# Layer C on blocks of 64 rows: the diagonal and the near levels of a decayed attention in wider tiles

## The edit

The constant NEAR goes from 32 to 64 and FAR from 5 to 6. The diagonal is computed on two blocks of 64 rows instead of four of 32 (16 matmuls of 64 columns for 32 of 32). Each near level has 16 matmuls of 32 columns with weights 64 wide, for 32 of 16 columns with weights 32 wide. Level 5 (width 32) joins the near levels: its matmuls still have 32 columns, its result goes through a predicated copy on VectorE, and ScalarE's copy of it falls away. Level 6 is 8 matmuls with weights 64 wide, for 16 with weights 32 wide. The predicated copies take 256 elements a partition, for 128, and there are six for a group, for five. ScalarE copies the near tiles in two blocks of 64 rows, one step later, for four of 32. The mask and identity tables grow by 144 columns (72 KB in all), and the near tiles of the groups lie in the two halves of `normed`.

```diff
--- before.py
+++ after.py
@@ -27,7 +27,7 @@
 ROPE_THETA, ROT = 500000.0, 16
 LEVELS = [1, 2, 4, 8, 16, 32, 64]
 NEG = -1.0e30
-NEAR, FAR = 32, 5
+NEAR, FAR = 64, 6
 HB = 64
 PK = 2
 PIECE = PK * NC
@@ -65,7 +65,7 @@
     at = 0
     for name, n in [("causal_neg", P), ("cos", ST * ROT // 2), ("sin", ST * ROT // 2), ("upper", P),
                     ("after", P), ("sb_neg", P), ("neg_ones", P), ("ones", P), ("sb_bias", P), ("stack", 16),
-                    ("levels", HB * (len(LEVELS) - 1)), ("ident64", HB), ("near", 16 * FAR), ("near_ident", NEAR)]:
+                    ("levels", HB * (len(LEVELS) - 1)), ("ident64", HB), ("near", NEAR // 2 * FAR), ("near_ident", NEAR)]:
         CONST[name] = (at, n)
         at += n
     return at
@@ -102,7 +102,7 @@
     ang = np.arange(S, dtype=np.float32)[:, None] * inv.astype(np.float32)[None, :]
     for name, f in (("cos", np.cos), ("sin", np.sin)):
         put(name, f(ang).astype(np.float32).reshape(ST, P, half).transpose(1, 0, 2).reshape(P, -1))
-    near, c = np.arange(P)[:, None] % NEAR, np.arange(16)[None, :]
+    near, c = np.arange(P)[:, None] % NEAR, np.arange(NEAR // 2)[None, :]
     put("near", np.concatenate([(near // (2 * n) == c // n) & (near // n % 2 == 0) for n in LEVELS[:FAR]], 1))
     put("near_ident", near == np.arange(NEAR)[None, :])
     return t
@@ -3345,7 +3345,6 @@
         whole[n] = scr[:, at:at + 2048 // n]
     ci, cg = view(big, 0, ST, D), view(big, 2048, ST, D)
     att, att1 = view(big, 4096, 16, P), view(big, 6144, 8, P)
-    near_att = normed[:, 0, NC:D].rearrange("p (j n) -> p j n", n=NEAR)
     c_sq = [view(scr, 4096 + g * 1024, ST, 4, P) for g in range(2)]
     GB = 1024
 
@@ -3510,7 +3509,7 @@
         return att[:, 8 * g:8 * g + 8, :]
 
     def group_near(g):
-        return near_att[:, 8 * g:8 * g + 8, :]
+        return normed[:, g, NC:D].rearrange("p (j n) -> p j n", n=NEAR)
 
     def pe_c_diag(g):
         pe.wait_ge(act, "C.silu", g)
@@ -3544,7 +3543,7 @@
             at = GB * g + P * j
             if n < NEAR:
                 for lo in range(0, P, NEAR):
-                    last = mm(psum[lo:lo + NEAR, b, 16 * j:16 * j + 16].rearrange("p (b n) -> p b n", n=n),
+                    last = mm(psum[lo:lo + NEAR, b, HB * j // 2:HB * (j + 1) // 2].rearrange("p (b n) -> p b n", n=n),
                               kd_f[:, at + lo:at + lo + NEAR],
                               qd[:, at + lo:at + lo + NEAR].rearrange("p (b two n) -> p b two n", two=2, n=n)[:, :, 1, :],
                               loose=True)
@@ -3558,7 +3557,7 @@
     def pe_c_across(g):
 
         i = len(LEVELS)
-        pe.wait_ge(act, "C.kept", i - 2, g)
+        pe.wait_ge(dve, "C.kept", i - 2, g)
         pe.wait_ge(dve, "C.right", i, g)
         pe.wait_ge(dve, "C.left", i, g)
         for j in range(4):
@@ -3598,9 +3597,9 @@
         else:
             dve.wait_ge(dve, "C.diag", g)
         dst = group_near(g).rearrange("p j (b two n) -> p j b two n", two=2, n=n)[:, :, :, 1, :]
-        mask = c_("near", 16 * i, 16 * (i + 1)).rearrange("p (b n) -> p b n", n=n)
-        src = psum[:, c_bank(i, g), 0:128].rearrange("p (j b n) -> p j b n", j=8, n=n)
-        dve.q.copy_predicated(dst, mask.bitcast(I32).unsqueeze(1).broadcast_to([P, 8, 16 // n, n]), src).then_inc(
+        mask = c_("near", HB // 2 * i, HB // 2 * (i + 1)).rearrange("p (b n) -> p b n", n=n)
+        src = psum[:, c_bank(i, g), 0:S].rearrange("p (j b n) -> p j b n", j=8, n=n)
+        dve.q.copy_predicated(dst, mask.bitcast(I32).unsqueeze(1).broadcast_to([P, 8, HB // 2 // n, n]), src).then_inc(
             dve.done, dve.mark("C.kept", i, g))
 
     def act_c_near(g):
@@ -3734,11 +3733,8 @@
                 act.q.preload_act_table_set("silu_and_others")
             elif s == 16:
                 act.q.preload_act_table_set("natural_log_exp_and_others")
-            elif s in (19, 24):
-                g = s // 24
-                act_c_near(g)
-                act_c_kept(FAR, g)
             if s in (20, 25):
+                act_c_near(s // 25)
                 act_c_kept(LAST, s // 25)
             elif s in (21, 26):
                 act_c_att1(s // 26)
@@ -3800,9 +3796,9 @@
                 dve_c_k(s // 4 - 1)
             elif s in (6, 10):
                 dve_c_gate(s // 4 - 1)
-            if 14 <= s <= 18:
+            if 14 <= s <= 19:
                 dve_c_kept(s - 14, 0)
-            if 19 <= s <= 23:
+            if 19 <= s <= 24:
                 dve_c_kept(s - 19, 1)
             if s in (20, 24):
                 dve_token_half("C", s // 4 - 1, c_dst(s // 4 - 1), s // 4 % 2 ^ 1, "n10")
```

## What the kernel has to compute

```python
G = jnp.cumsum(to_chunks(log_f, L), -2)
...
diff = G_[..., :, None, :] - G_[..., None, :, :]
pair_decay = jnp.exp(jnp.where(incl, diff, -jnp.inf))
attn = jnp.einsum("bhld,bhlsd,bhsd->bhls", q_, pair_decay, k_)
o = jnp.einsum("bhld,bhdv->bhlv", qd_, state) + jnp.einsum("bhls,bhsv->bhlv", attn, v_)
state = gl_[..., :, None] * state + jnp.einsum("bhld,bhlv->bhdv", kd_, v_)
```

## Where the time went without the edit

| | before |
|---|---|
| median of three runs | 943.03 us |
| profiled execution | 943.11 us, span 941.4 us |
| PE busy | 933.1 us (99%), 6974 matmul records |
| DVE (VectorE) busy | 757.2 us (80%) |
| ACT (ScalarE) busy | 622.8 us (66%) |
| chain that ended last | PE 89%, DVE 5%, ACT 5%, DMA 1% |
| granted clock of TensorE | 0.999 of full speed |

### One profiled run, no edit

One profiled execution on the slowest core, in us unless ns is written; L12 is line 12 of the kernel. 1 busy time (PEld: TensorE's weight loads), 2 busy tenths in 40 slices (PEclk: granted clock), 3 DMA queues, 4 the chain that ended last, 5 costly groups with the idle time before them and its releaser, 6 DMA issues.

```text
span 941.4 us, 17163 instructions
## 1 busy us (share of the span) xinstructions
PE 933.1 (99%) x6974; PEld 813.2 (86%) x6974; DVE 757.2 (80%) x1215; ACT 622.8 (66%) x1045; POOL 15.5 (2%) x28
## 2 busy tenths in 40 slices
PE   9999999999999999999999999999999999999997
PEld 7878879988889987889888888899888898888886
DVE  5787778556867998787999888877976789988885
ACT  6566776447767766578776666777456777666664
POOL 0000000000000000000000000004000000000000
PEclk9999999999999999999999999999999999999999
DMA  8635454643253433254566555545544536665551
GB/s 309 247 112 151 141 177 146 220 150 114 90 179 122 167 107 125 91 188 149 183 233 210 192 191 180 198 135 157 161 135 157 202 132 204 227 201 185 194 199 48
DMA packets 44654, 157.80 MB, mean 168 GB/s; under 512 B 4896, under 2 KB 6432, under 8 KB 44576
## 3 DMA queue, kind: packets, MB, share of 16 engines
q1 hardware_dynamic: 43568, 154.02, 49.3%
q0 software_dynamic: 576, 2.10, 0.6%
q10 hardware_dynamic: 432, 0.59, 0.2%
HBM read 155.65 MB, written 1.05 MB: 166 GB/s over the span
## 4 chain that ended last, share of the span: by engine, by line
PE 89%; DVE 5%; ACT 5%; DMA 1%; issue 0%; SPq 0%; ACTq 0%; DVEq 0%
PE psum L429 86%; PE psum L438 3%; ACT w_hi L394 1%; DVE w_lo L407 1%; ACT scr L3142 1%; DVE scr L3152 1%; DMA x_res<-in_x 1%; ACT normed L570 0%; ACT w_early L394 0%; DVE scr L3460 0%; ACT u_both L2964 0%; DVE scr L3134 0%; DVE scr L3128 0%; ACT L3252 0%; DVE scr L2298 0%
## 5 line engine op out<-in xcount | busy, mean ns | idle before, releaser
L407 DVE TENSOR_TENSOR w_lo<-raw,w_hi 128x1024 fp32r<-128x1024 f32 x241 | 290.9, 1219 | 41.8 <-ACT w_hi L394 41.4
L394 ACT ACTIVATE w_hi<-raw 128x1024 fp32r<-128x1024 f32 x241 | 249.6, 1052 | 40.9 <-PE psum L429 33.0
L429 PE MATMUL psum<-w_hi,u_hi 128*128 128x512 f32 x336 | 135.2, 403 | 0.2 <-DVE u_lo L655 0.2
L429 PE MATMUL psum<-w_hi,u_lo 128*128 128x512 f32 x336 | 131.0, 391 | 0.0
L429 PE MATMUL psum<-u_both,w_hi 128*128 128x512 f32 (+1 forms) x544 | 125.6, 378 | 0.3 <-ACT w_hi L394 0.3
L429 PEld LDWEIGHTS psum<-u_both,w_hi 128*128 128x128 f32 x544 | 97.6, 188 | 20.2 <-ACT w_hi L394 2.0
L429 PE MATMUL psum<-w_lo,u_hi 128*128 128x512 f32 x336 | 103.9, 390 | 0.0
L429 PE MATMUL psum<-u_hi,w_hi 128*128 128x256 f32 x320 | 81.6, 287 | 0.0
L429 PE MATMUL psum<-u_lo,w_hi 128*128 128x256 f32 x320 | 80.0, 283 | 0.0
L429 PEld LDWEIGHTS psum<-w_hi,u_hi 128*128 128x128 f32 x336 | 63.0, 188 | 14.4 <-issue 2.1
L429 PEld LDWEIGHTS psum<-w_lo,u_hi 128*128 128x128 f32 x336 | 63.0, 188 | 14.1 <-DVE w_lo L407 0.3
(11 more groups left out here) (335 smaller groups left out, 1590.8 us busy)
## 6 DMA issues: line engine op xcount, KB each, us to landing
raw<-in_pieces SPq DMA_DIRECT2D x287, 512.0 KB, 3.7
post_gain<-in_norm_gains POOLq DMA_DIRECT2D x4, 512.0 KB, 3.9
x_res<-in_x SPq DMA_DIRECT2D x4, 256.0 KB, 5.4
const<-in_table SPq DMA_DIRECT2D x1, 672.0 KB, 4.9
out_x<-x_res SPq DMA_DIRECT2D x1, 512.0 KB, 2.6
cols<-in_cols SPq DMA_DIRECT2D x1, 384.0 KB, 5.3
raw<-in_pieces ACTq DMA_DIRECT2D x1, 256.0 KB, 4.6
raw<-in_pieces SPq DMA_DIRECT2D x1, 256.0 KB, 4.4
```

Source lines behind the costliest of these rows:

```text
L394: act.q.activation(w_hi[slot[i]][:, :], raw[i % RAW][:, :], ACT.Copy).then_inc(act.done, act.mark("hi", i))
L407: dve.q.tensor_tensor(w_lo[slot[i]][:, :], raw[i % RAW][:, :], w_hi[slot[i]][:, :].bitcast(F32), ALU.subtract).then_inc(dve.done, dve.mark ...
L429: return pe.q.matmul(o, lhs, rhs, start=start, stop=stop, **kw)
```

## Expected

TensorE was taken to set the pace, so only PE time counted: near levels -0.2 to -1.6 us, diagonal +0.6, the rest nothing. Net most likely -0.4, giving 942.6 us, range 940.6 to 944.6.

## On the chip

The kernel now needs 0.53% more time.

| | before | after |
|---|---|---|
| median | 943.18 us | 948.3 us (947.95 to 948.38) |
| ratio, 95% interval | | 1.0053 [1.0043, 1.0063] |
| span of the profiled execution | 941.4 us | 946.5 us |
| matmul records on PE | 6974 | 6558 |
| granted clock of TensorE | 0.999 | 1.000 |

What follows compares the result with a forecast made beforehand.

Steps and rivals of the forecast that it cites:

- the price of a near level: Ten near levels, 32 records of 32 columns on two blocks: 0.48 to 0.62 us against 0.64, saving 0.2 to 1.6.
- Level 5 keeps its shape: Level 5, 32 records of 32 columns at 0.59 us, or 0.48 to the next block, was taken to stay unchanged.
- The diagonal: The diagonal becomes 32 records of 64 columns, about 0.9 us against 0.6: +0.6 us for both groups.
- Level 6: The last level has half the records but one block at a time: about no change.
- The way to the other side: TensorE's cost goes by loaded width, each near level takes about 0.9 us, the kernel about 946; slower given 0.13.
- the copies have slack: VectorE's twelve copies of 256 elements for ten of 128, and ScalarE's fewer copies, have slack: nothing counted.
- The growth of the table: The larger table adds some 74 KB, expected to hide behind PE.

## Looking back

### Why the prediction was wrong

It forecast 942.6 us, a small change at most; the kernel came out at 948.3, 5.1 us slower.

**The main cause.** A matmul record takes its block of TensorE's columns nearly twice as long with weights 64 wide as with weights 32 wide, and blocks work side by side. With the matmuls of a near level (one of those that the change packs into blocks of 64 rows for 32) put in order block by block, records of one block started 58 to 59 ns apart at 64 weight columns and 31 to 32 ns apart at 32. The change halved the records of a near level, 64 to 32, but also the blocks, four to two. So each block still gets 16 records, and each of them takes longer: as an estimate 16 times 58 is 0.93 us and 16 times 32 is 0.51. Measured to the start of the next weights, a near level took 1.05 us after the change, for 0.66 before. When the matmuls of the diagonal and the levels alone went back to 32 rows, with all the larger tiles and copies kept, the kernel took 943.98 us: 4.3 of the 5.1 us were gone.

**The sum, with the measured terms.** Starts of the weight loads in the two traces give: ten near levels, 1.05 for 0.66 us each, +3.9; level 5, 0.93 for 0.47 (676.09 to 676.56) in one group and 1.05 for 0.63 in the other, +0.9; the diagonal of the second group, 0.93 for 0.57, +0.4. That is +5.2 us, and the spans differ by 5.1.

**The step that failed: the price of a near level.** It said that 32 records of 32 columns on two blocks would cost "0.48 to 0.62 us against 0.64", taken from level 5. That level had the same moved columns and the same number of records, but weights of 32. The estimate left out the one size that the change doubled, and read the rows as if only moved columns and neighbours counted. This reading is refuted from both sides: with half of the queries moved and weights still 64 wide, the kernel stayed at 948.17 us; with half of the keys as weights and all 32 columns moved it fell to 944.21 us, and there a level did take 0.63 us. None of the rows that the price was read from has weights 64 wide.

**"Level 5 keeps its shape" was wrong** for the same cause. Its moved columns stayed at 32, but its weights went from 32 to 64 wide, and it rose by 0.4 to 0.5 us in each group.

**The diagonal was right in the second group, from a row of another shape.** About 0.9 us for 0.6 was forecast, from level 6, which moved 64 columns through weights 32 wide. It is 0.93 for 0.57. The diagonal now has 64 of both, and 64 columns on either side cost about the same here. In the first group it cost nothing: TensorE waits behind it for the scaled queries anyway, with 0.61 us idle before the first level in the kernel before and 0.25 us after.

**Level 6** went as forecast, about no change: in the second group 1.07 us (708.36 to 709.43) for 1.01, half the records with weights twice as wide, one block at a time.

**The way to the other side was named but priced low in chance.** It said that TensorE pays for the loaded width since only two wide blocks fit side by side, with about 946 us. That is what the runs show; it was given 0.13. Its time took 28 ns a record where the trace has 33 from start to start, and it left level 5 at its old price.

**That the copies have slack held only in the changed kernel.** There TensorE's slower levels give VectorE the time: the keys of the level at 673.97 us were ready at 672.62. With the matmuls back in blocks of 32, they were ready at 672.78 for a level that started at 672.89. TensorE waits for the keys of two levels there (0.46 and 0.54 us idle where 0.35 is the rule), and 0.8 us stay lost, though that ratio's interval just includes 1. Doing each copy twice in the kernel before cost 1.2 us, with waits for keys at the same two levels. In both profiles these waits are only part of the lost time (some 0.3 and 0.6 us); the rest are stops of TensorE whose cause is open. The growth of the table showed no effect ahead of layer C: the first level starts at 657.73 us in the changed kernel and at 657.78 before.

### What to carry to other kernels

When small matmuls are packed into blocks of TensorE's columns, a count of instructions is not a price. Multiply the time that one record takes its block by the number of records on each block. Here that time was 32 ns where weight and moved columns were at most 32, and 56 to 59 ns where either was 64. To the start of full-width weights, a level took 0.1 to 0.2 us more than this product, where no stop lay in it. When you take a price from a neighbouring row, check that all three sizes match, weight columns, moved columns and blocks, and ask of a row that matches in two what the third does. Order the matmuls so that neighbours lie in different blocks, and spread those that leave blocks idle.

### What the runs showed of the hardware that was not expected

The order of the independent matmuls within a level is worth 0.7 us at weights of 64 columns (16 matmuls, 1.05 to 1.77) and 1.2 us at 32 (32 matmuls, 0.66 to 1.82). Moving 16 or 32 columns costs nearly the same at weights of 32 (0.66 and 0.69 us a level), as does moving 16, 32 or 64 at weights of 64 (0.93 us to a start of the same shape). Moving 64 columns at weights of 32 costs as much as weights of 64 do: 1.01 us for 32 records on two blocks. Whether the load or the multiply sets the time in each case was not separated.

Runs of short records have stops in them that no engine explains. In the profiled run with the matmuls back in blocks of 32, TensorE stood still amid the diagonal of the second group:

```profile
677.25 0.35 PEld L429 LDWEIGHTS psum<-feat 128*32 128x32 f32 x28
678.26 0.39 PEld L429 LDWEIGHTS psum<-feat 128*32 128x32 f32 x35 [0.67 <-issue]
```

The run with the doubled copies has one of 0.28 us before 682.57, and the one with levels 5 and 6 on four blocks one of 0.18 us before 666.20. Two more hide inside levels: 0.24 us after the tenth record of the level at 672.89 with the matmuls back in blocks of 32, and 0.25 us after the tenth record of the level at 673.23 with the doubled copies. Both levels had just waited for their keys. What makes these stops was not tried. The profiled span with the matmuls back (942.8 us) lies 1.4 us over the kernel before: 0.73 us of it is the stop amid the diagonal, 0.24 the one at 672.89, 0.3 the waits for keys, and 0.1 a later start of the first level. The median lies 0.8 us over; how much of that is such stops and how much the copies stays open.
